# The routing stage of a decoder step: load order, two more points in the selection, two late state copies

### Which function is being tuned?

```python
h = x + W_out [ rms_norm(oa, subln_g) * (1 - lam_init) ; ob ]        # oa, ob: the two attention mixers
xb = rms_norm(h, norm2_g)                                            # channel(): y = h + peer(xb)
q = einsum('td,dc->tc', xb, w_q).reshape(PEER_BLOCK, PEER_HEADS, 2, D_KEY // 2)
s = einsum('thcd,hcnd->thcn', q, sub_keys)                           # 8 heads, 2 sides, 128 keys
v1, i1 = top_k(s[:, :, 0], 16); v2, i2 = top_k(s[:, :, 1], 16)
cand = (v1[..., :, None] + v2[..., None, :]).reshape(..., 256)
sc, sel = top_k(cand, 16)                                            # 16 experts for each row and head
expert, g = cid[sel], softmax(sc)
# then: a = xb . u[expert]; y = sum of g * gelu(a) * v[expert]
```

### What was edited?

The start of the stage gets another order of loads and other waits in front of them. The selection yields at two more points, inside the second half of the first `top16` (after 5 and after 13 of 16 groups). `add_residual` and `invert_norm` move to these, except for the last tile; the sample's pieces move by a point or more. For tile 8 `std_mixed` and `norm_mixed` move later, and so does the load of its mixed rows in SP's order. POOL begins the copies of the last two samples when these rows are loaded. ACT gets one small Sqrt (`sqrt_table`) behind the two copies of each tile. Semaphores that covered several constants are split.

```diff
 (SP)
-            sp.dma_start(qs ...).then_inc(past_consts_loaded, 16)
-            sp.dma_start(kn ...).then_inc(past_consts_loaded, 16)
-            sp.dma_start(bias[:, :], io["bias_b"]).then_inc(past_consts_loaded, 16)
-            sp.dma_start(sel[:, :, :], io["sel_b"]).then_inc(past_consts_loaded, 16)
-            load_k(0)
-            sp.dma_start(g2T ...) (subln ...) (iota ...) (g2_rows ...)  .then_inc(consts_loaded, 16)
+            sp.dma_start(qs ...).then_inc(new_loaded, 16)
+            sp.dma_start(kn ...).then_inc(new_loaded, 16)
             T = tiles[0]
             sp.dma_start(m_rows[:, :], io["mix"][T * P:T * P + P, :]).then_inc(m_loaded, 16)
+            sp.dma_start(subln ...) (g2T ...)  .then_inc(gains_loaded, 16)
+            sp.wait_ge(new_loaded, 32)
+            load_k(0)
+            sp.dma_start(bias ...) (sel ...)  .then_inc(bias_loaded, 16)
             sp.dma_start(x_rows[:, :], io["x"][T * P:T * P + P, :]).then_inc(x_loaded, 16)
+            sp.dma_start(iota ...).then_inc(iota_loaded, 16)
+            sp.dma_start(g2_rows ...).then_inc(g2_rows_loaded, 16)
             load_k(1)
             for n, T in enumerate(tiles):
                 if n + 1 < N:
                     T1 = tiles[n + 1]
                     sp.wait_ge(mT_in_psum, n * 2 + 2)
-                    if T1 == TILES - 1:
-                        sp.wait_ge(o_stored, 16 * DB)
-                    sp.dma_start(m_rows[:, :], io["mix"][T1 * P:T1 * P + P, :]).then_inc(m_loaded, 16)
+                    if T1 < TILES - 1:
+                        sp.dma_start(m_rows[:, :], io["mix"][T1 * P:T1 * P + P, :]).then_inc(m_loaded, 16)
...
+                if n == N - 2:
+                    sp.wait_ge(o_stored, 16 * DB)
+                    sp.dma_start(m_rows[:, :], io["mix"][(TILES - 1) * P:TP, :]).then_inc(m_loaded, 16)
 (POOL)
+            pool.wait_ge(new_loaded, 32)
             load_v(0)
             for b in range(DB):
...
-                pool.wait_ge(h_ready, b + 1)
+                if b < DB - 2:
+                    pool.wait_ge(h_ready, b + 1)
+                    move_state(pool, io, 0, b, state_moved)
+                    move_state(pool, io, 1, b, state_moved)
+            pool.wait_ge(m_loaded, 16 * N)
+            for b in range(DB - 2, DB):
                 move_state(pool, io, 0, b, state_moved)
                 move_state(pool, io, 1, b, state_moved)
 (ACT)
             def front(n):
+                if n == N - 1:
+                    std_mixed(n)
                 for b in range(2):
                     act.wait_ge(mT_in_psum, n * 2 + b + 1)
...
+                nc.scalar.activation(sqrt_table[:, :], eps[:, :], ACT.Sqrt)
                 act.wait_ge(h_ready, n + 1)
...
-                if n + 1 < N:
+                if n + 1 < N - 1:
                     std_mixed(n + 1)
...
             w_out, w_q, sub_keys = weights
+            act.wait_ge(m_loaded, 16)
+            act.wait_ge(new_loaded, 32)
             act.dma_start(w_out[:, :, :], ...).then_inc(w_out_loaded, 16)
 (DVE)
                         ins = nc.vector.max_index(idx[:, g, part], vals[:, g, part], src[:, g, :])
+                        if half and last_read is not None and g in (4, 12):
+                            yield
...
-            dve.wait_ge(consts_loaded, 64)
+            dve.wait_ge(gains_loaded, 32)
...
             for n in range(N):
-                if n + 1 < N:
+                if n + 1 < N - 1:
                     norm_mixed(n + 1)
                 point = 0
                 for _ in selection(n, Steps()):
                     point += 1
                     if n + 1 < N:
-                        if point == 2:
+                        if point == 1 and n + 1 == N - 1:
+                            norm_mixed(n + 1)
+                        elif point == (4 if n + 1 == N - 1 else 2):
                             add_residual(n + 1)
-                        elif point == 3:
+                        elif point == (5 if n + 1 == N - 1 else 3):
                             invert_norm(n + 1)
-                        elif point == 4:
+                        elif point == 6:
                             gain_rows(n + 1)
                     if n + 1 < DB:
-                        if point == 4:
+                        if point == 5:
                             scale_past(n + 1)
-                        elif point == 5 and n + 2 < DB:
+                        elif point == 6 and n + 2 < DB:
                             bias_past(n + 2)
-                        elif point == 6:
+                        elif point == 8:
                             take_past(n + 1)
```

More of the change, by code:

```diff
@@ L1042, in sample_and_route @@
         eps = sb("eps", [P, 1])
+        sqrt_table = sb("sqrt_table", [P, 1])
         top_e = sb("top_exps", [P, PH, TOPK])
@@ L1065, in sample_and_route @@
         o = sb("past_o", [DQ, SEG])
-        consts_loaded = sem("c4_loaded")
+        iota_loaded = sem("iota4_loaded")
         m_loaded = sem("m_loaded")
@@ L1099, in sample_and_route @@
         picks_stored = sem("picks_stored")
-        past_consts_loaded = sem("past_consts_loaded")
+        new_loaded, bias_loaded = sem("new_q_k_loaded"), sem("past_bias_loaded")
+        gains_loaded, g2_rows_loaded = sem("gains_loaded"), sem("g2_rows_loaded")
         k_loaded, v_loaded = sem("past_k_loaded"), sem("past_v_loaded")
@@ L1131, in load_k @@
                 sp.dma_start(kbuf[:, :, :, :].rearrange("p j h t -> p (j h t)"), io["win_k"][b, :, :]).then_inc(k_loaded, 16)
-            sp.dma_start(qs[:, :, :], io["qkT"][8:12, :, SEQ:NT].rearrange("h p t -> p h t")).then_inc(past_consts_loaded, 16)
-            sp.dma_start(kn[:, :, :], io["qkT"][12:16, :, SEQ:NT].rearrange("h p t -> p h t")).then_inc(past_consts_loaded, 16)
-            sp.dma_start(bias[:, :], io["bias_b"]).then_inc(past_consts_loaded, 16)
-            sp.dma_start(sel[:, :, :], io["sel_b"]).then_inc(past_consts_loaded, 16)
-            load_k(0)
-            sp.dma_start(g2T[:, :], io["g2"]).then_inc(consts_loaded, 16)
-            sp.dma_start(subln[:, :], io["subln"]).then_inc(consts_loaded, 16)
-            sp.dma_start(iota[:, :], io["iota"]).then_inc(consts_loaded, 16)
-            sp.dma_start(g2_rows[:, :], io["g2_row"].partition_broadcast(P).rearrange("p a d -> p (a d)")).then_inc(consts_loaded, 16)
+            sp.dma_start(qs[:, :, :], io["qkT"][8:12, :, SEQ:NT].rearrange("h p t -> p h t")).then_inc(new_loaded, 16)
+            sp.dma_start(kn[:, :, :], io["qkT"][12:16, :, SEQ:NT].rearrange("h p t -> p h t")).then_inc(new_loaded, 16)
             T = tiles[0]
             sp.dma_start(m_rows[:, :], io["mix"][T * P:T * P + P, :]).then_inc(m_loaded, 16)
+            sp.dma_start(subln[:, :], io["subln"]).then_inc(gains_loaded, 16)
+            sp.dma_start(g2T[:, :], io["g2"]).then_inc(gains_loaded, 16)
+            sp.wait_ge(new_loaded, 32)
+            load_k(0)
+            sp.dma_start(bias[:, :], io["bias_b"]).then_inc(bias_loaded, 16)
+            sp.dma_start(sel[:, :, :], io["sel_b"]).then_inc(bias_loaded, 16)
             sp.dma_start(x_rows[:, :], io["x"][T * P:T * P + P, :]).then_inc(x_loaded, 16)
+            sp.dma_start(iota[:, :], io["iota"]).then_inc(iota_loaded, 16)
+            sp.dma_start(g2_rows[:, :], io["g2_row"].partition_broadcast(P).rearrange("p a d -> p (a d)")).then_inc(g2_rows_loaded, 16)
             load_k(1)
@@ L1241, in fold_past @@
             def fold_past(b):
+                pe.wait_ge(bias_loaded, 32)
                 pe.wait_ge(o_scaled, b + 1)
@@ L1306, in transpose_picks @@
                 ins.then_inc(picks_in_psum, 1)
-            pe.wait_ge(past_consts_loaded, 64)
+            pe.wait_ge(new_loaded, 32)
             past_scores(0)
@@ L1445, in gain_rows @@
                     dve.wait_ge(xr_ready, n + 1)
+                    dve.wait_ge(g2_rows_loaded, 16)
                     since(dve, xg_stored, rows_before(n) * 16)
@@ L1450, in past_blocks @@
                 nc.vector.memset(q_all[:, :, :, :], 0.0).then_inc(zeroed, 1)
-                dve.wait_ge(past_consts_loaded, 64)
+                dve.wait_ge(new_loaded, 32)
                 dve.wait_ge(zeroed, 1)
@@ L1460, in bias_past @@
                 dve.wait_ge(scored, b + 1)
+                dve.wait_ge(bias_loaded, 32)
                 since(dve, e_transposed, 2 * b)
@@ L1549, in selection @@
                 since(dve, picks_in_psum, dense_before(n))
+                dve.wait_ge(iota_loaded, 16)
                 for c, first in ((0, 1), (1, 0)):
```

### What does the profiler show before the change?

How to read it: one execution, slowest core, us unless ns; L and a number is a source line. 1 busy time by engine, 2 the same in 40 slices (tenths; PEclk the granted TensorE clock), 3 DMA queues, 4 the chain that set the end, 5 groups by cost and what they waited for, 6 DMA issues and landing times. The chain is left out here.

```text
span 3597.3 us, 57325 instructions
## 1 busy us (share of the span) xinstructions
PE 3156.1 (88%) x20115; PEld 2650.1 (74%) x20115; DVE 2660.4 (74%) x6267; ACT 1200.6 (33%) x2247; POOL 1267.1 (35%) x1190
## 2 busy tenths in 40 slices
PE   6999588999578886467399999999999999999998
PEld 5778255666346655357389999989999999899997
DVE  6554355333128986899579889889899898898988
ACT  5443244444123331279432322222223222222231
POOL 0000123222200000000146566566565665656654
PEclk9999799999788888789799999999999999999999
DMA  4312779888577785036899999999999999999997
GB/s 147 120 65 76 243 255 314 309 272 278 198 277 269 266 291 198 29 89 194 243 377 348 346 343 350 350 345 362 337 344 352 349 350 349 350 348 337 352 347 271
DMA packets 393712, 993.05 MB, mean 276 GB/s; under 512 B 36977, under 2 KB 159826, under 8 KB 390162
## 3 DMA queue, kind: packets, MB, share of 16 engines
q0 software_dynamic: 147104, 595.57, 45.9%
q1 hardware_dynamic: 244034, 383.53, 31.1%
q10 hardware_dynamic: 2368, 11.54, 0.8%
HBM read 911.56 MB, written 146.44 MB: 294 GB/s over the span
## 5 line engine op out<-in xcount | busy, mean ns | idle before, releaser
L1991 PE MATMUL banks<-x_hi,u_hi 128*128 128x320 f32 x2048 | 634.1, 310 | 53.9 <-DVE x_lo L2087 53.9
L1991 PE MATMUL banks<-x_lo,u_hi 128*128 128x320 f32 x2048 | 634.0, 310 | 0.0
L1991 PE MATMUL banks<-x_hi,u_lo 128*128 128x320 f32 x2048 | 633.9, 310 | 0.0
L1952 POOL DMA_INDIRECT uv_row<-in_v_rows,expert_tok x384 | 491.9, 1281 | 354.6 <-DVE y_tok L2141 245.7
L1952 POOL DMA_INDIRECT uv_row<-in_u_rows,expert_tok x384 | 501.7, 1306 | 296.8 <-DVE dots L2115 196.6
L2141 DVE SCALAR_TENSOR_TENSOR y_tok<-uv_row,share,y_tok 128x1024 f32<-128x1024 f32 x415 | 532.5, 1283 | 2.9 <-DMA uv_row<-in_v_rows,expert_tok 0.6
L2115 DVE CUSTOM_DVE_ANT_0 uv_row<-uv_row,x_tok 128x1024 f32<-128x1024 f32 x416 | 507.2, 1222 | 0.2 <-issue 0.2
L2008 PE MATMUL banks<-v_hi,coef_hi 128*128 128x512 f32 x1280 | 499.2, 390 | 5.1 <-issue 5.1
L2008 PE MATMUL banks<-v_lo,coef_hi 128*128 128x512 f32 x1280 | 499.1, 390 | 0.0
L2008 PE MATMUL banks<-v_hi,coef_lo 128*128 128x512 f32 x1280 | 498.7, 390 | 0.0
L1991 PEld LDWEIGHTS banks<-x_hi,u_hi 128*128 128x128 f32 x2048 | 385.5, 188 | 55.3 <-DVE x_lo L2087 54.1
(11 more groups left out here) (247 smaller groups left out, 5363.8 us busy)
## 6 DMA issues: line engine op xcount, KB each, us to landing
keys_ps<-in_cache_k SPq DMA_DIRECT2D x256, 256.0 KB, 5.0
values_ps<-in_cache_v POOLq DMA_DIRECT2D x256, 256.0 KB, 4.6
uv_raw<-in_u SPq DMA_DIRECT2D x128, 512.0 KB, 6.9
uv_raw<-in_v SPq DMA_DIRECT2D x128, 512.0 KB, 6.6
scratch_gates<-stage SPq DMA_DIRECT2D x10, 4096.0 KB, 23.4
gates<-scratch_gates SPq DMA_DIRECT2D x128, 320.0 KB, 6.2
out_win_k_out<-in_state_k POOLq DMA_DIRECT2D x8, 4088.0 KB, 14.3
out_win_v_out<-in_state_v POOLq DMA_DIRECT2D x8, 4088.0 KB, 26.3
```

Source lines behind the costliest of these rows:

```text
L1952: pool.indirect_dma_start(out=rows[n % ROWS][:, :], out_offset=None, in_=io["u_rows" if kind == "u" else "v_rows"], in_offset=bass.Indirec ...
L1991: ins = nc.tensor.matmul(bank[:, c, 0:CH], u[r][a][:, k * P:(k + 1) * P], x2[b][:, k, c * CH:(c + 1) * CH], start=(k == 0 and a == b), sto ...
```

### How long did it take before?

| | us |
|---|---|
| median of 3 runs (lowest, highest) | 3595.84 (3595.48, 3597.39) |
| the profiled execution, its span | 3598.92, 3597.3 |
| starts of the selections of tiles 0, 6, 7, 8 | 1062.97, 1369.45, 1448.77, 1498.39 |
| busy over the span: PE, DVE, ACT, POOL | 88%, 74%, 33%, 35% |

### What was expected?

The prediction took the routing stage's ring of DVE and other engines, its slow start and a late last load as the bound. 12.5 + 22.5 + 32.3 - 9.7 = 57.6 us gave a median of 3538, range 3526 to 3556.

### Faster or slower?

Change in run time: -1.4%.

The changed kernel took 3547.03 us (median), the kernel before 3596.61 us beside it: a ratio of 0.9856, 95% interval [0.9837, 0.9875]. Of the changed kernel's four executions one took 4036.76 us, at a granted clock of 0.761; the ratio goes by the other three, 3542.08 to 3547.37 us. The profiled execution took 3547.37 us, its span 3545.7; before it was 3598.92. So the profiled times differ by 51.6 us; 57.6 were forecast.

The account below looks back on a forecast made before the run.

Parts of the forecast that it names:

- The ring of DVE and the other engines: Ordinary round of 51.1 us: DVE makes h after 19.34, other engines need 31.8 more to the scores DVE awaits.
- the stall ahead of selection 7: Selection 7 began 79.3 us after selection 6: late load of tile 8's rows, whose squares stood ahead in ACT's order.
- The start: Stage start to first selection: W_out begins 11.2 us earlier, with the Sqrt at tile 0 a gain of 12.5 us.
- the middle, 995: Stage start: time at which ACT begins on the mixed rows, taken between bounds 992.7 and 997.9.
- The Sqrt's 1.28 us at tile 0: First tile: the table load moves into ACT's idle time during W_out, so 1.28 us leave the way to h's root.
- Six rounds: Selections 0 to 6: earlier addition and reciprocal cut 306.5 us to 284, gain 22.5, bounds 20 to 25.
- The last two rounds: Selection 6 to 7: 47.0 for 79.3 us, gain 32.3; 7 to 8: 59.3 for 49.6, loss 9.7.
- The start gives next to nothing: Rival, stage start: keys and values beside W_out make it or ACT's third issue late; costs 11 us, 3549; chance 0.15.
- The last load is late: Rival, selection 7: tile 8's rows still need 23.6 us, DVE stands, 12 of 32 us go; 3550; chance 0.05.
- The rounds did shorten: Against the rival that rounds stay near 50 us, only 6 of the 22.5 us gained; 3554; chance 0.12.
- The experts kept their clock: Against the rival that the experts' clock drops, each hundredth costing some 21 us, 3620 at 0.94; chance 0.04.
- The sum: Whole kernel: gains and losses total 57.6 us, profiled 3598.92 to 3541.3, median 3595.84 to 3538.

Follow-up runs that it names:

- undo_points: Changed kernel without the two new selection points, so h's addition stands behind all 16 MAX_INDEX again: 3563.20 us, ratio 0.9902 to the kernel before.
- undo_copies: Changed kernel with the last two samples' state copies back behind h of their tiles: 3557.80 us, ratio 0.9887 to the kernel before.
- undo_start: Changed kernel with the old load order and waits at the stage's start: 3552.46 us, ratio 0.9868 to the kernel before.
- undo_sqrt: Changed kernel without the one line of the small Sqrt: 3553.78 us, ratio 0.9874 to the kernel before.
- norm_early: Changed kernel with tile 8's norm behind the first sixteen MAX8 of selection 7, not at its first point: 3536.64 us, ratio 0.9826 to the kernel before.
- small_late: Changed kernel with sub-keys on SP, W_out ahead of values and second keys, tile 8's norm earlier, and sub-keys, iota, broadcast gain behind tile 1's row loads: 3521.22 us.

### Why was the prediction right, point by point?

**The bound.** The ring of DVE and the other engines was read rightly: undo_points leaves DVE's work at 276 us and gives back the waits. The reading of the stall ahead of selection 7 named the late load and ACT's order together. undo_copies shows that the load, late again, makes no stall once tile 8's squares and norm stand later. The old order with a timely load was not run; ACT stood there from 1397.7 on (the squares began at 1438.04 after 40.4 us) and the load was issued only at 1414.45, so with a landing in 3 to 4 us about 20 of the 40.4 would have stayed, an estimate from these rows.

**The start**, 12.5 us forecast, 6.76 measured (6.25 by the stage's own time): the one term that was mis-sized. The step that failed is the choice of the middle, 995, between two bounds for ACT's freedom, 992.7 (the issue takes as long as before) and 997.9 (it ends 3.6 us ahead of W_out's landing). ACT was free at 1000.9. The second bound was the rule that held in all seven traces with this issue on ACT. With W_out's landing as issue plus time to landing, ACT's third issue ended ahead of it by

| before | changed | undo_start | undo_points | undo_copies | undo_sqrt | norm_early |
|---|---|---|---|---|---|---|
| 3.6 | 3.4 | 3.6 | 3.5 | 3.6 | 3.4 | 3.4 |

us, whether the issue took 14.7 us or 24.8. Of the 6 us by which 995 was early, 2.9 are this choice, 2.8 are the landing itself (1004.3, not the 1001.5 of equal shares), and 0.3 are left. What followed, 10.6 us from the squares to W_out, came out at 11.0. W_out so began 4.7 us earlier (1012.08 in place of 1016.76), not 11.2; its products took 14.59 us in place of 15.54, which the forecast had not counted. The Sqrt's 1.28 us at tile 0 are confirmed by undo_sqrt (1.35). The upper end that was given for this gain, 14.1, should read 13.5 (1016.76 less 992.7 and 10.6).

**Six rounds**, 22.5 forecast and 22.3 measured; single rounds lasted 46.6 to 47.9 against 47 to 48. The addition came 16.26 us into the round (16.3 forecast), the reciprocal 3.22 later (3.3), and the clock stayed higher, 0.95 over the rounds. undo_points and undo_sqrt give 16.1 and 4.5 us of it to the points and to the Sqrt; the rest of 22.3 is not parted.

**The last two rounds**, 32.3 and -9.7 forecast, 32.2 and -9.8 measured, h of tile 8 at 30.5 us into selection 7 (30.2 forecast, though the terms named there add up to 30.0). The copies had landed 55.3 us behind the first issue, as forecast (55).

**The rivals.** "The start gives next to nothing" priced 11 us and came by half: its mechanism, keys and values beside W_out, is the one that runs, and W_out landed 2.8 us later than equal shares would give. "The last load is late" was priced at 12 us; made to happen in undo_copies, it cost 8.9. The rounds did shorten. The experts kept their clock of 0.98 and their time.

**The sum.** 57.6 against 51.6 us between the profiled executions: 5.74 of the gap is the start, the rest the rounds. The median lies 9 us above the forecast, 3 more than that, because the sum was carried over to a median that lay 3.1 below the profiled execution of before, while the changed kernel's profiled execution lies 0.3 above its own.

### What carries over to other kernels?

An engine that issues a DMA can be held by the issue itself: put no third large load on an engine that has work waiting, or put it on a queue whose engine has nothing else to do. Where two bounds for a time rest on different mechanisms and the one row at hand fits both (here 14.86 us, which also ended 3.6 us ahead of the landing), the middle is a time that neither gives; price both as rivals, or find a second case that parts them. When loads are reordered for the first consumer, look for the second: freeing W_out made W_q late by 6.76 us in one trace and left it 0.6 us to spare in another; with the loads that nobody needs yet behind both it had 2.7.

### What did the runs show of the hardware?

- The third DMA issue on ACT held the engine for 14.7 to 24.8 us and let go 3.4 to 3.6 us ahead of the landing of the first of the three loads (4 MB, with 4 MB more behind it), in seven traces. What limits it was not tried. The same load issued on SP took 0.43 us in three kernels and 0.72 in small_late. The Trainium skill (DMA: Bandwidth & Descriptors, Issuing engines are not separate DMA queues) counts the sequencer's time to start a DMA as usually small beside the transfer; here it was 24.2 us of the 42.8 that the sub-keys took to land, and the measurement decides.
- W_out's 4 MB landed 19.2 to 32.3 us after their issue, by what else was in flight, while 368 to 402 GB/s moved in all (mean over each flight).
- W_out's 32 matmuls took 13.97 us in an ordinary round. At a stage's start they took 14.1 to 15.6 us directly behind transposes, and 15.6 to 17.0 where PE had waited 1.2 to 9.8 us for their data. So an earlier start of W_out can give back 1.0 to 2.4 us of what it gains (against the changed kernel's 14.59). The first half of W_q's products behind it took 8.8 to 10.0 us in the former case and 7.4 to 8.8 in the latter, so part of this comes back; both stretches together took 22.9 to 24.6 us in all eleven traces.
